# First norm's offset moved from GpSimd in the mixer to a rank-one TensorE product in the last stage

**Profiler page.** The page is one execution under the profiler, slowest core; times in us unless marked ns, Lnnn a source line. Parts: engine busy times, 40 slices in busy tenths (PEclk is TensorE's granted clock), DMA queues, the critical chain, the costliest instruction groups (busy, mean ns, idle before and its releaser), DMA issues. The chain is left out here.

```text
span 1631.2 us, 25759 instructions
## 1 busy us (share of the span) xinstructions
PE 1398.7 (86%) x7082; PEld 774.3 (47%) x7082; DVE 1300.8 (80%) x3336; ACT 795.6 (49%) x1443; POOL 533.2 (33%) x388
## 2 busy tenths in 40 slices
PE   5987899999999999999997643899999999997565
PEld 1113555666656666666665322444444454443221
DVE  0521999989989898989999126899989999995588
ACT  0411344444344434444443200788888888885122
POOL 0002024455544344445544430122222222220653
PEclk9998899999999999999997665899999999998798
DMA  9955002111110111111111128557996322232897
GB/s 323 399 218 170 16 1 79 53 53 52 52 51 28 39 52 39 52 52 52 39 43 41 39 87 287 185 201 266 333 346 256 117 104 103 104 114 99 233 331 245
DMA packets 90720, 218.28 MB, mean 134 GB/s; under 512 B 8034, under 2 KB 42758, under 8 KB 88591
## 3 DMA queue, kind: packets, MB, share of 16 engines
q1 hardware_dynamic: 65554, 136.25, 23.3%
q0 software_dynamic: 11808, 43.00, 8.8%
q10 hardware_dynamic: 13277, 38.20, 6.0%
HBM read 165.90 MB, written 51.56 MB: 133 GB/s over the span
## 5 line engine op out<-in xcount | busy, mean ns | idle before, releaser
L969 DVE SCALAR_TENSOR_TENSOR y_sum<-uT,w_dw_cols,y_sum 128x128 f32<-128x128 f32 (+1 forms) x1972 | 511.2, 344 | 0.0
L1690 DVE SCALAR_TENSOR_TENSOR w_gate_up_lo<-w_gate_up_ring,w_gate_up_hi 128x2048 f16<-128x2048 f16 x96 | 219.4, 2287 | 35.0 <-ACT w_gate_up_hi L1612 35.0
L1612 ACT ACTIVATE w_gate_up_hi<-w_gate_up_ring 128x2048 f16 x96 | 182.8, 1907 | 60.4 <-SPq L1570 39.5
L1096 PE MATMUL bank<-w_in_hi,hT_hi 128*128 128x512 f16 (+3 forms) x544 | 193.9, 356 | 1.1 <-DVE hT_lo L1078 1.1
L1096 PE MATMUL bank<-w_in_lo,hT_hi 128*128 128x512 f16 (+3 forms) x544 | 193.6, 356 | 0.0
L1096 PE MATMUL bank<-w_in_hi,hT_lo 128*128 128x512 f16 (+3 forms) x544 | 193.2, 355 | 0.0
L1593 POOL COPY slot_index<-slot_token 128x1 int32 (+1 forms) x48 | 57.0, 1188 | 350.1 <-PE eturn L1754 307.5
L1733 PE MATMUL ps_up<-w_gate_up_hi,slot_rowsT_hi 128*128 128x512 f16 x384 | 147.2, 383 | 21.8 <-DVE slot_rowsT_lo L1715 21.8
L1733 PE MATMUL ps_up<-w_gate_up_lo,slot_rowsT_hi 128*128 128x512 f16 x384 | 146.8, 382 | 0.0
L1733 PE MATMUL ps_up<-w_gate_up_hi,slot_rowsT_lo 128*128 128x512 f16 x384 | 146.7, 382 | 0.0
L727 POOL TENSOR_TENSOR y_small<-y_small,mhalf 128x1 f32<-128x1 f32 (+1 forms) x17 | 9.3, 549 | 364.3 <-DVE y_small L1000 364.3
(11 more groups left out here) (256 smaller groups left out, 2935.9 us busy)
## 6 DMA issues: line engine op xcount, KB each, us to landing
w_ada_ring<-in_w_ada SPq DMA_DIRECT2D x12, 2048.0 KB, 14.7
expert_rows<-out_rows ACTq DMA_DIRECT2D x48, 512.0 KB, 2.7
w_gate_up_ring<-in_w_gate SPq DMA_DIRECT2D x16, 1024.0 KB, 8.7
w_gate_up_ring<-in_w_up SPq DMA_DIRECT2D x16, 1024.0 KB, 12.0
w_down_ring<-in_w_down SPq DMA_DIRECT2D x16, 1024.0 KB, 12.9
x_h<-in_x_prompt SPq DMA_DIRECT2D x16, 512.0 KB
x_res<-in_x_prompt SPq DMA_DIRECT2D x16, 512.0 KB, 3.3
hidden<-h SPq DMA_DIRECT2D x16, 512.0 KB, 2.6
```

The costliest lines, as they stand in the source:

```text
L969: dve.scalar_tensor_tensor(total, u, w, y_sum[:, c, :n], ALU.mult, ALU.add).then_inc(taps_done, 1)
L1096: mm = pe.matmul(out, x[xp][:, k, :n], w[wp][:, k, cols], start=(k == 0 and wp == xp), stop=(k == KD - 1 and xp == 1))
L1612: act.activation(gate_up_parts[0][:, at, k:k + KD // 2, :, :].rearrange("p k a n -> p (k a n)"), w_gate_up[:, bass.ds(b, 1), k:k + KD // 2 ...
L1690: dve.scalar_tensor_tensor(flat[1], w_gate_up[:, bass.ds(b, 1), k, :, :].rearrange("p b k a n -> p (b k a n)"), W_SCALE, flat[0], ALU.mult ...
```

**Starting point.**

| what | us |
|---|---|
| time, median of 3 runs | 1631.21 (1630.44 to 1633.43) |
| the profiled execution: time, span | 1632.99, 1631.2 |
| TensorE busy | 1398.7 (86%) |
| VectorE busy | 1300.8 (80%) |
| ScalarE busy | 795.6 (49%) |
| GpSimd busy | 533.2 (33%) |
| mixer, 300 to 640 us: TensorE, VectorE, GpSimd busy | 332.05, 315.72, 157.10 |
| last stage, 1530 to 1631 us: TensorE, VectorE, GpSimd busy | 61.41, 85.17, 52.25 |

**Task.**

```python
x = layer_norm(ALPHA * x + (1 + g1) * mix, ln1_g, ln1_b)   # mixer's end
h2 = x * (1 + sc2) + sh2                                   # input of router and experts
ff = hier_moe(h2, ...)
x = layer_norm(ALPHA * x + (1 + g2) * ff, ln2_g, ln2_b)    # last stage
```

**Modification.** The addition of `ln1_b` to `n1` on GpSimd goes, with the load of the broadcast row. `normed1` then holds the normed rows with gain and without offset. In `finish`, `ln1_b` is loaded as one row on one partition, VectorE fills a row of ones, and TensorE adds for each half tile a product of the two (one row deep) into the same PSUM bank, between the two identity products.

```diff
@@ mix, SyncE
-                sp.dma_start(ln1_rows[:, 1, :], a["ln1_b"].to_broadcast([P, D])).then_inc(ln_rows_loaded, 16)
...
-                        sp.wait_ge(x1_ready, count(2, j, 2))
+                        sp.wait_ge(x1_ready, count(1, j, 1))
                         sp.dma_start(normed1[token_rows(j), :], n1[:n, :]).then_inc(n1_stored, 16)
@@ mix, GpSimd
                         pool.tensor_tensor(n1[:n, :], n1[:n, :], ln1_rows[:n, 0, :], ALU.mult).then_inc(x1_ready, 1)
-                        pool.wait_ge(x1_ready, count(2, j, 1))
-                        pool.tensor_tensor(n1[:n, :], n1[:n, :], ln1_rows[:n, 1, :], ALU.add).then_inc(x1_ready, 1)
@@ finish
+        ln1_offset = sb("ln1_offset", [1, D])
+        ones = sb("ones_row", [1, P])
...
+                sp.dma_start(ln1_offset[:], a["ln1_b"]).then_inc(offset_loaded, 16)
                 for t in range(2, X1_RING):
                     load_x1(t)
...
+                dve.memset(ones[:], 1.0).then_inc(ones_ready, 1)
                 dve.wait_ge(rows_loaded, 64)
...
                     for h in range(2):
                         cols = slice(h * 512, (h + 1) * 512)
+                        if t == 0 and h == 0:
+                            pe.wait_ge(ones_ready, 1)
+                            pe.wait_ge(offset_loaded, 16)
                         pe.matmul(ps_v[b][h][:n, :], ident[:n, :n], x1[xb][:n, cols], start=True, stop=False)
+                        pe.matmul(ps_v[b][h][:n, :], ones[:, :n], ln1_offset[:, cols], start=False, stop=False)
                         pe.wait_ge(gated, 2 * t + h + 1)
                         pe.matmul(ps_v[b][h][:n, :], ident[:n, :n], picked[:n, pb, cols], start=False, stop=True).then_inc(added, 1)
```

More of the change, by code:

```diff
@@ L512, in mix @@
         rows = sb("rows", [P, 5, D])
-        ln1_rows = sb("ln1_rows", [P, 2, D])
+        ln1_rows = sb("ln1_rows", [P, 1, D])
         hT = [sb(f"hT_{part}", [P, KD, P], F16) for part in ("hi", "lo")]
@@ L758, in step @@
                         if is_tile(j, 0):
-                            pool.wait_ge(ln_rows_loaded, 32)
+                            pool.wait_ge(ln_rows_loaded, 16)
                         pool.tensor_tensor(n1[:n, :], n1[:n, :], ln1_rows[:n, 0, :], ALU.mult).then_inc(x1_ready, 1)
-                        pool.wait_ge(x1_ready, count(2, j, 1))
-                        pool.tensor_tensor(n1[:n, :], n1[:n, :], ln1_rows[:n, 1, :], ALU.add).then_inc(x1_ready, 1)
                     if (j := lagged(i, 2)) is not None:
@@ L843, in step @@
                             act.wait_ge(n1_stored, count(16, j))
-                            act.wait_ge(x1_ready, count(2, j))
+                            act.wait_ge(x1_ready, count(1, j))
                         act.activation(n1[:n, :], v1[:n, :], ACT.Identity, scale=l_small[:n, 1:2], bias=l_small[:n, 2:3]).then_inc(n1_ready, 1)
@@ L1807, in finish @@
         gated = sem("f_gated")
+        offset_loaded = sem("ln1_offset_loaded")
+        ones_ready = sem("ones_row_ready")
         added = sem("residual2_added")
```

**Outcome.** The edit cost 0.68% of the run time.

The changed kernel took 1643.28 us (median of 8 runs, 1639.07 to 1650.99), the kernel before 1634.03 us (8 runs, 1630.30 to 1636.53): a ratio of 1.0068, with a 95% interval from 1.0040 to 1.0096. A second measurement, with 12 runs, gave 1.0039 (1.0018 to 1.0060). It is slower, and 1643.28 us lies outside the predicted range.

The account below looks back on a forecast made before the run. The prediction took TensorE to set the mixer's pace and the added products to just fit its waits in the last stage; -1 us at the mixer's end and +1.5 us at the last stage's start gave about +0.5, 1632 us (1628.5 to 1637.5).

Parts of the forecast that it names:

- The mixer off GpSimd's path: Mixer's end: without GpSimd's addition the last store leaves 2.35 us earlier, the router's last sum then closes; gain about 1 us.
- One product costs 0.86 us at the higher clock: Last stage: two added products, 1.72 us per tile, just fit TensorE's 1.70 us wait; VectorE held at most 0.1 us.
- Three extra products ahead of the second tile's statistics: Last stage's start, lower clock: they cost 3 x 0.86 = 2.6 us if the clock rises at about the same moment.
- The gathers that follow: Last stage, after its start: queued DMA with waits of its own may swallow about half of 2.6 us, leaving +1.5 us.
- The other side: Last stage: lower clock lasts or returns, three or four tiles lose 2 us each, about 1638 us; slower's chance 0.30.

**Why the prediction was wrong.**

The forecast was no difference (1632 us, 1628.5 to 1637.5); measured were 1643.28 us against 1634.03, ratio 1.0068 (1.0040 to 1.0096), and 1.0039 (1.0018 to 1.0060) in a second measurement. The forecast started from 1631.21 us for the kernel before, the median of 3 runs; with 8 runs it is 2.8 us higher.

**Main cause.** The added products on TensorE in the last stage cost the time, and most of it is due to their shape, one row deep. With the mixer's half alone and no products the kernel took 0.9969 of the time before (0.9942 to 0.9997); with the same 34 products padded to 128 rows 0.9996 (0.9976 to 1.0016); with one-row products 1.0039 to 1.0068. With one-row products in the first two tiles alone it was 1.0041 (1.0019 to 1.0062), in the other fifteen alone 1.0020 (0.9996 to 1.0044).

Gating below is VectorE's multiplication of a tile's gathered expert rows; there are 17 tiles, 0 to 16. The last stage from the gating of tile 0 to the end, one execution each, leaves out what happened in the stages ahead of it:

| kernel | us |
|---|---|
| before | 113.3 |
| changed mixer, no products | 113.1 |
| all products, padded to 128 rows | 115.9 |
| one-row products in the first two tiles alone | 118.9 |
| one-row products in the other fifteen alone | 121.1, of which 6.5 are one long fall of the clock |
| one-row products in all (two executions) | 119.8, 120.2 |

So of the 6.5 us that the last stage lost, padding won back 3.9 us; 2.6 us remain with three products per half tile instead of two even at full depth, most of it at the stage's start.

The two traces divide the 6.1 us between their spans (1631.2 and 1637.3 us) at the gating of tile 0, tile 2 and tile 16:

| stretch | before, us | after, us | difference |
|---|---|---|---|
| up to gating of tile 0 | 1517.93 | 1517.55 | -0.38 |
| tile 0 to tile 2 | 14.17 | 18.95 | +4.78 |
| tile 2 to tile 16 | 84.93 | 86.00 | +1.07 |
| tile 16 to the end | 14.17 | 14.80 | +0.63 |

The largest part, 4.78 us, arises in the first two tiles, where TensorE runs at the lower clock and VectorE waits for it.

1. *The mixer off GpSimd's path, about 1 us gained at its end.* Right. From GpSimd's last gain product to the next stage it took 6.86 us instead of 7.90, and it began 0.29 us behind the router's last sum, as forecast. That the two traces differ by only 0.38 us at the gating of tile 0 has other reasons: this execution came to the gain product 2.65 us later, and from the next stage's start to that gating it took 2.0 us less.

2. *One product costs 0.86 us at the higher clock, so two more per tile just fit into TensorE's wait of 1.70 us, and VectorE is held by 0.1 us a tile at most.* This step failed: the term was mis-sized. 0.86 us holds for a product whose weight load runs under the product before it. A one-row product, and the 128-row product behind it, begin with their own load and cost 1.05 us. That is 0.19 us at each change of depth, four times per tile; six products (5.16 us) with them and some 0.1 us of waiting for gated rows take TensorE 6.03 us per tile, more than the 5.4 us from one gating to the next before. TensorE became the slower engine, and VectorE waited 0.51 us in nearly every tile. Padding the product to 128 rows, with as many products as before, brought the pitch back to 0.86 us and the tile to 5.6 us. The Trainium skill, page "TensorEngine Tiling (Array Packing)", section "Key Properties", has that a change of the tiling mode drains TensorE. If a one-row product runs in another mode than a 128-row one, which no trace here shows, the 0.19 us at every change between them would agree with it. The Trainium skill, page "TensorE: Matmul & The Clock Gate", section "The mechanism", has a load pulled ahead of products in flight where it goes to a row group without conflict or to the background weight buffer. Here the loads among 128-row products start 0.43 us ahead of their own product, and those at a change of depth do not.

3. *Three extra products ahead of the second tile's statistics cost 3 x 0.86 = 2.6 us, if the clock rises at about the same moment.* This failed most. The clock rose later: two of the three products ran at the lower clock at 1.9 and 2.0 us, the third at 1.05, together 4.9 us, and VectorE's waits in these tiles rose by 4.8 us (7.27 to 12.06). From the first gated product to the first product at the higher clock it took 12.1 us before, 14.8 in the changed kernel and 15.1 when it was traced again, 15.0 with one-row products in the first two tiles alone, 12.0 with them in the others alone, 11.9 with none, and 10.6 with the 128-row form. So with one-row products at the start the rise came 2.7 to 3.0 us later. An estimate from these numbers: a rise 2.8 us later, with products at about half the rate until then, costs 1.4 us on top of the 2.6, which makes 4.0 of the 4.8 us; the rest is of the size of what the changes of depth add at the lower clock (pitches of 1.84 and 1.89 us in tile 0, for 1.70 before). For the 128-row form, whose rise came 1.5 us earlier than before, the same estimate gives 2.6 - 0.7 = 1.9 us, and from the gating of tile 0 to that of tile 2 it lost 1.94 us.

4. *The gathers that follow swallow about half of what the start costs.* No. The start passed on in full: there is no wait for a gather in these tiles, and with the one-row products in the first two tiles alone the stretch from tile 2 to tile 16 grew no shorter (85.49 us, before 84.93). What gathers did hide is the dearer tile of point 2. Before, waits for gathers and short stretches at the lower clock already stretched the 5.4 us to 84.93 / 14 = 6.07 us per tile; after, TensorE sets 86.00 / 14 = 6.14. VectorE's waits for gathers, without the first, fell from 5.0 to 1.2 us. So the higher price per tile cost only 1.07 us in this trace.

5. *The other side, with a chance of 0.30 for slower: the lower clock lasts or returns, three or four tiles lose 2 us each, and 1638 us.* This is near to what came: 4.8 us lost in two tiles at the lower clock, where it lasted. The sum itself had no term for a later rise.

What stays open: the other runs of the changed kernel are slower than its profiled one, up to 1650.99 us, and runs of the kernel before spread as well, by 6 us and more. In the longer executions that were traced most of the excess lies ahead of the last stage. The mixer's last gain product began at 961.9 to 964.5 us in the four traces that kept a granted clock of 1.00 from 300 to 800 us; with 0.99 it began at 966.1 us, with 0.98 at 974.0, with 0.97 at 977.9 and with 0.96 at 983.3. These are executions of the kernel before and of six kernels with the changed mixer in common, so most of the spread between them goes with the clock in the mixer and not with the products. A long fall in the last stage is rarer in the traces: with the products in tiles 2 to 16 alone one lasted some 13 us and cost 6.5 us, while before such falls were over in about 3 us. Why the clock falls in the mixer in some executions is open, and no execution of the changed kernel near 1650 us was traced, so for its own longer runs this is likely and not shown.

**What to carry to other kernels.**

Price a product by the pitch where its shape meets that of its neighbours, not by the pitch among those neighbours: one that is one row deep among 128-row products pays for two exposed weight loads, and zero rows up to the full depth can be cheaper, as here. Where an engine has slack on average, look at the few tiles where it is the one waited for (here the first two, at the lower clock), since an addition is paid in full there. Moving work from an idle engine off the path to one that paces a stage can only win what the path sees, here 1 us.

**What the runs showed of the hardware that was not expected.**

- A change between one-row and 128-row float32 products costs 0.19 us each time at the higher clock (1.05 against 0.86 us).
- One-row products didn't hasten the clock's rise: 14.8 to 15.1 us from the first gated product to it with them in the first two tiles (three traces), about 12 without (three), 10.6 with 128-row products in their place (one).
- Fourteen microseconds, nearly all busy with 64-row float32 products and one one-row product ahead of the first gated one, left the granted clock at 0.50, and it rose 20.8 us behind the first gated product (1517.22 to 1538.04, one trace).
- Executions differed most in the mixer: with a granted clock of 0.96 instead of 1.00 from 300 to 800 us, its last tile came some 20 us later (one trace); such lengthening appeared with and without the added products.
